# Norm sums one turn earlier, and first rows ahead of the rotary tables, in the projections of a hybrid attention layer

## What was changed

The `st` step of a ka or qa product is put into the turn that follows its own slot, where two turns were counted before. A new step `tab` stands in the list behind the six row steps of the first group; ScalarE's two sines and one exponential, and VectorE's table products, are done there and not ahead of the list. VectorE still works out the angles ahead of the list, and the two angle ranges now have a buffer each, so the second doesn't wait for the first sine.

```diff
         def stats():
             O.add("st", tag, s, t, b, u, n, O.use(6), O.nth("stg"))
-        O.later(2, stats)
+        O.later(1, stats)
...
     for fn in rows(0):
         fn()
         O.turn()
+    O.add("tab")
...
-        ang, nf, rr, tt_ = st.f32(512), st.f32(512), st.f32(512), st.f32(512)
+        ang, nf, tt_ = st.f32(512), st.f32(512), st.f32(512)
+        rrs = [st.f32(512) for _ in range(2)]
...
         def act_p(q, e):
-            for n, dst in enumerate((sin_tm, cos_tm)):
-                q.wait_ge(prep, prep_end[n])
-                e.activation(out=dst, in_=rr, func=AF.Sin).then_inc(trig_done, 1)
-            q.wait_ge(rb_in, 16)
-            e.activation(out=relb, in_=relb, func=AF.Exp).then_inc(rb_exp, 1)
             for t in plan_p:
                 k = t[0]
-                if k == "tt" and t[2] == 1:
+                if k == "tab":
+                    for n, dst in enumerate((sin_tm, cos_tm)):
+                        q.wait_ge(prep, prep_end[n])
+                        e.activation(out=dst, in_=rrs[n], func=AF.Sin).then_inc(trig_done, 1)
+                    q.wait_ge(rb_in, 16)
+                    e.activation(out=relb, in_=relb, func=AF.Exp).then_inc(rb_exp, 1)
+                elif k == "tt" and t[2] == 1:
...
             for n, shift in enumerate((0.0, PI / 2)):
-                q.wait_ge(trig_done, n)
+                rr = rrs[n]
...
-        def dve_p(q, e):
-            e.memset(ones1, 1.0).then_inc(con_ms, 1)
-            dve_trig(q, e)
+        def dve_tables(q, e):
             q.wait_ge(trig_done, 2)
...
+        def dve_p(q, e):
+            e.memset(ones1, 1.0).then_inc(con_ms, 1)
+            dve_trig(q, e)
             for t in plan_p:
                 k = t[0]
-                if k == "tt" and t[2] != 1:
+                if k == "tab":
+                    dve_tables(q, e)
+                elif k == "tt" and t[2] != 1:
```

## The program it belongs to

```python
xn = rms_norm(h, norm_mix_g)                    # over 1024 features
proj = einsum('bsd,de->bse', xn, w_in)          # 1024 -> 2592
qa, ka, va, c_q, c_kv, k_rope = split(proj, cuts)
qa = rms_norm(qa.reshape(b, s, 8, 64), qnorm_a_g)   # norm over each head's 64
ka = rms_norm(ka.reshape(b, s, 8, 64), knorm_a_g)
...
qb = apply_rope(rms_norm(rms_norm(c_q) @ w_uq), positions)   # sin and cos tables
kb = apply_rope(rms_norm(concat(rms_norm(c_kv) @ w_ukv, k_rope)), positions)
out = layer_tail(dilated_attention(qa, ka, va), causal_attention(qb, kb, vb))
```

## The kernel as it stood

| | |
|---|---|
| median of 3 runs | 1517.6 us |
| the profiled execution: time | 1519.35 us |
| its span on the slowest core | 1517.8 us (cores 1499.1 to 1517.8) |
| TensorE busy | 1276.9 us (84%) |
| ScalarE busy | 737.9 us (49%) |
| VectorE busy | 559.0 us (37%) |
| GpSimd busy | 333.8 us (22%) |
| TensorE busy from 0 to 38 us | 2.17 us |
| TensorE busy from 38 to 418 us, ten stretches of 38 us | 28.47 to 35.95 us in each |
| DMA busy share, windows 0 to 38, 38 to 76, 76 to 114 us | 0.99, 1.18, 0.27 |

### One profiled run, no edit

How to read it: one execution, slowest core, us unless ns; L and a number is a source line. 1 busy time by engine, 2 the same in 40 slices (tenths; PEclk the granted TensorE clock), 3 DMA queues, 4 the chain that set the end, 5 groups by cost and what they waited for, 6 DMA issues and landing times.

```text
span 1517.8 us, 23095 instructions; the slowest of 8 cores (1499.1 to 1517.8 us)
## 1 busy us (share of the span) xinstructions
PE 1276.9 (84%) x7064; PEld 604.1 (40%) x7064; DVE 559.0 (37%) x938; ACT 737.9 (49%) x1357; POOL 333.8 (22%) x344
## 2 busy tenths in 40 slices
PE   0988878889875678666699999688899999999998
PEld 0444444444432334333333333244444444444444
DVE  5544455554521136776611211135431330321321
ACT  2556566465545677555599999622320220310310
POOL 4152151331500135677221101122100000000000
PEclk9999999999987777777799999899999999999999
DMA  9925424332266632652385655099902102002001
GB/s 176 195 82 141 127 71 131 96 98 62 43 140 128 135 86 53 141 119 65 83 139 109 116 110 101 18 212 273 208 2 75 37 1 83 28 15 70 29 28 56
DMA packets 110359, 147.31 MB, mean 97 GB/s; under 512 B 39040, under 2 KB 83072, under 8 KB 109472
## 3 DMA queue, kind: packets, MB, share of 16 engines
q1 hardware_dynamic: 60096, 89.41, 20.6%
q0 software_dynamic: 25248, 26.06, 12.0%
q10 hardware_dynamic: 24896, 30.37, 8.7%
HBM read 130.03 MB, written 41.70 MB: 113 GB/s over the span
## 4 chain that ended last, share of the span: by engine, by line
PE 64%; ACT 8%; DMA 8%; issue 5%; DVE 4%; POOL 4%; SPq 3%; ACTq 2%; DVEq 0%; POOLq 0%
PE pp L902 15%; PE pp L912 15%; PE pp L833 9%; PE pp L868 8%; DMA h_d<-arena 4%; PE pp L700 4%; PE pp L686 4%; ACT arena L1052 3%; PE pp L708 3%; POOL arena L1430 2%; PE pp L772 2%; SPq L1522 1%; PE pp L675 1%; ACT arena L956 1%; PE pp L667 1%
## 5 line engine op out<-in xcount | busy, mean ns | idle before, releaser
L1052 ACT ACTIVATE arena<-pp,arena 128x1024 bf16<-128x1024 f32 (+7 forms) x384 | 296.9, 917 | 68.5 <-issue 36.4
L833 PE MATMUL pp<-arena 96*128 96x512 bf16 (+3 forms) x640 | 190.5, 366 | 52.1 <-ACT arena L1052 40.6
L1076 ACT ACTIVATE arena<-pp 128x512 f32<-128x512 f32 x128 | 76.4, 597 | 315.5 <-PE pp L902 313.8
L902 PE MATMUL pp<-arena 128*128 128x512 bf16 x1024 | 223.6, 381 | 0.0
L912 PE MATMUL pp<-arena 128*128 128x512 bf16 x1024 | 221.7, 379 | 0.0
L868 PE MATMUL pp<-arena 128*65 128x512 bf16 (+3 forms) x640 | 192.9, 371 | 14.0 <-DVE arena L1268 12.6
L1408 POOL TENSOR_TENSOR arena<-arena 64x512 bf16<-64x512 f32 x64 | 88.4, 1382 | 367.6 <-DMA arena<-rd_d 361.2
L902 PEld LDWEIGHTS pp<-arena 128*128 128x128 bf16 x1024 | 100.7, 98 | 122.0 <-issue 2.5
L912 PEld LDWEIGHTS pp<-arena 128*128 128x128 bf16 x1024 | 100.2, 98 | 120.8
L1312 DVE TENSOR_TENSOR arena<-arena 128x512 bf16<-128x512 f32 x128 | 88.6, 693 | 136.7 <-ACT arena L1076 136.7
L833 PEld LDWEIGHTS pp<-arena 96*128 96x128 bf16 x640 | 52.1, 100 | 167.0 <-issue 154.0
(11 more groups left out here) (143 smaller groups left out, 1454.2 us busy)
## 6 DMA issues: line engine op xcount, KB each, us to landing
arena<-xr SPq DMA_DIRECT2D x48, 512.0 KB, 6.3
arena<-w_ff POOLq DMA_DIRECT2D x16, 1024.0 KB, 17.4
arena<-rd_d SPq DMA_DIRECT2D x32, 256.0 KB, 3.9
h_d<-arena SPq DMA_DIRECT2D x16, 512.0 KB, 8.8
arena<-h_d SPq DMA_DIRECT2D x16, 512.0 KB, 3.5
out<-arena SPq DMA_DIRECT2D x16, 512.0 KB, 2.7
va_d<-arena SPq DMA_DIRECT2D x8, 520.0 KB, 5.0
vb_d<-arena SPq DMA_DIRECT2D x8, 520.0 KB, 8.1
```

The costliest lines, as they stand in the source:

```text
L833: mm = e.matmul(pairs[p][:, lo * 128:hi * 128], lhsT=P["K"][:, n * 128:(n + 1) * 128], rhs=P["Q"][:, lo * 128:hi * 128], start=True, stop= ...
L902: mm = e.matmul(ps[b], lhsT=W13[:, kk, f * 128:(f + 1) * 128], rhs=hnT4[:, c, kk, :], start=(kk == 0), stop=(kk == 7))
L1052: e.activation(out=pf[:, i0 * 128:1024], in_=pairs[p][:, i0 * 128:1024], func=AF.Exp, scale=rkB3[:, n, h:h + 1]).then_inc(e_done, 1)
L1076: e.activation(out=rl[n % 2], in_=ps[b], func=AF.Relu).then_inc(free[b], 1)
```

## Expected

TensorE was taken to bound the projections. New waits of 33 us, less 21 and 3 us of bank waits and 1 us at the start, gave 8 to 9 us of loss: 1526 us, range 1512 to 1539.

## Measured

New time over old: 1.0221, so slower.

The changed kernel is slower: 1.0221 times the time of before (95% interval 1.019 to 1.0252), beside 1517.4 us for the kernel before; 1517.4 x 1.0221 = 1551 us.

What follows compares the result with a forecast made beforehand.

Steps and rivals of the forecast that it cites:

- The direction: Whole kernel: slower at chance 0.63, within 0.2% at 0.17, faster by over 0.2% at 0.2.
- the balance of the norm sums: Projections: 33 us lost as TensorE waits for squares, against bank waits of 21 and 3 us that should go.
- 21 + 3 us of bank waits given back: Projections: banks come free a slot earlier; the two largest waits for the scaled product, 11.0 + 9.6 us, and some smaller go.
- its four were to fall into the wait for the weights: First group: the first four of 48 new sum waits cost nothing, as TensorE waits there for weights anyway.
- 0.85 us for each wait: Each norm sum: 0.10 us to the square, 0.60 for the square, about 0.15 from ScalarE's end to TensorE.
- A transposition fills some 0.5 us of the wait behind half of the qa products: Norm sums of qa: a transposition takes some 0.5 us off 8 of the waits.
- The banks give back 21 to 24 us: Projections: sums one turn earlier free banks a slot earlier; 21 us of large waits and 3 us of smaller go.
- The start is worth 1 us, not 14: First group: operands come some 14 us earlier, but qa weights land at 81.6 us, so only 1 us is gained.
- TensorE is the bound, busy 31 to 35 of every 38 us: Projections: TensorE sets the pace, and what it waits for adds straight to the end of the stage.
- The rival named: qa weights land earlier, start gives most of 14 us, idle time swallows a third of new waits: near 1505 us; faster 0.2.

## Review

### Why the prediction was wrong

**The main cause: TensorE waits for ScalarE's square at each of the 48 norm sums.** These are TensorE's sums of squares for the norms, one behind each of 32 ka and 16 qa products. A sum that directly follows its own product leaves TensorE idle while ScalarE squares, 56.3 us in all in the changed kernel. Two runs show it. With the sums moved and the tables left alone the kernel took 1555.4 us; with the changed kernel's order kept, but 40 of the 48 sums taking the square of the product before (which leaves out their own norms), it took 1510.2 us instead of 1551.

**The direction was right, the size was not.** Forecast were 1526 us (range 1512 to 1539) and a sum of 8 to 9 us; it became 34. The failed step is the balance of the norm sums, 33 us lost in new waits against 21 + 3 us of bank waits given back, and it failed at the qa products. Split by the forecast's own terms, the 28 ka sums behind the first group (its four were to fall into the wait for the weights) cost 28 x 0.85 = 23.8 us, less the 3 us of small bank waits, which went with ka's sums: 21 us. With ka's sums moved and qa's left, the kernel took 1537.0 us, 22 us more than with the tables moved alone. The qa sums were to cost 16 x 0.85 - 8 x 0.5 = 9.6 us and give 21 back, a gain of 11 us; with only them moved the kernel took 1526.7 us, 12 us more. The 23 us between are nearly all of the 25 us by which the forecast missed. Term by term:

- *0.85 us for each wait* was a little small. In the plainest ka case the idle row reads 0.94 us: from the square's end to the sum it is 0.25 us, where 0.15 had been read off a sum that waited for another step of ScalarE; why it is longer stays open. A step from sum to sum grew by more, from 1.94 to 3.05 us, by 1.11. Where ScalarE has other work first, a wait is up to 1.7 us. With only ka's sums moved its 32 sums waited 34.3 us; that the ka part came out near its forecast all the same is in part luck, as more small bank waits went with it (6.9 us with the tables alone) than the 3 us counted.
- *A transposition fills some 0.5 us of the wait behind half of the qa products* was wrong. It is that of an earlier qb product (each qa product stands behind a qb product). It does stand there, but the square is late: on ScalarE it stands behind the logarithm of the qb product's heads, and that behind a reduction on VectorE. With only qa's sums moved its 16 sums waited 21.1 us, where the forecast's terms give 9.6. With that logarithm put behind the square as well, these waits fell to 9.2 us, but the kernel took 1529.6 us all the same, as the transposition then waited 20.8 us. The Trainium skill, in "TensorE: Matmul & The Clock Gate" (section "Architectural detail: the array is 16x 32x32, not 1x 128x128"), calls the queues of ScalarE and VectorE strictly first in, first out; the trace agrees, with the product that the square reads ended at 432.83 us and the square started at 433.89 us, behind that logarithm.
- *The banks give back 21 to 24 us*, as a sum one turn earlier lets VectorE scale the product and free its PSUM bank earlier, was right as to the row and wrong as to the time. All 27.5 us of waits for the scaled product went, but in the qa stretch other waits took their place: the sums' own, and the transposition's, which rose by 7.4 us (2.2 to 9.6). The freed banks brought no faster pace: three steps from one qb product to the next took 17.15 us instead of 15.09, because the scaled product, the reduction, that logarithm, the square and the sum now wait for each other in a ring whose round took up to 5.94 us. With that logarithm put behind the square, the second and third step fell to 5.00 us each.
- *The start is worth 1 us, not 14* held. With the tables moved alone the kernel took 1515.0 us, 0.14% or 2 us less than before. The first transpose came at 16.6 us instead of 29.5, but the weights for qa landed at 83.4 us, and TensorE waited 6.8 us for them (8.3 us with the tables alone).
- *TensorE is the bound, busy 31 to 35 of every 38 us* is read a little narrowly: the stretches go from 28.47 to 35.95 us, and the lowest, from 190 to 228 us, holds qa products.

**The ledger.** Up to the first score product of the attentions the changed kernel lost 36.4 us, each kernel on its slowest core. Of it are 56.3 for the squares, less 27.5 for the banks, plus 7.4 for the transposition, plus 6.8 for the qa weights, less 12.8 at the start (the wait for the first rows, 35.8 to 23.0): 30.2 us. TensorE's own busy time in that stretch grew by 3.7 us (347.4 to 351.1), of which 1.7 is one product at the lower clock, told below. The last 2.5 us are in smaller rows.

The rival named, that the qa weights would land earlier once other transfers move and the start would give most of its 14 us, didn't come about: they landed 71.4 us after their issue, 69.6 us before.

### What to carry to other kernels

An in-order engine needs somebody else's work between a product and the step that depends on another engine's answer to it. One slot of distance here hid a round trip that costs 1.1 us of TensorE time each in the ka stretch; before taking such a slot away, read the round trip from rows (product's end, the other engine's start and end, the dependent weight load) and follow the queue of the other engine for what stands ahead. A bank wait that vanishes is a gain only if nothing else bounds that stretch, so price it by the step from one product to the next, not by the row of waits. Add up each stretch by itself: here one sum over both hid that the ka part was about right and the qa part had the wrong sign. And work brought forward into a time in which the transfers are full runs up against the last load.

### What the runs showed of the hardware

**The clock fell in the long wait for the weights.** In the changed kernel TensorE stood idle for 6.8 us in front of the qa weights, and then eight products took 3.57 us, where the same eight took 1.89 us in the kernel before, at 82.76 us, without a wait. After the 8.3 us wait of the run with the tables alone they took 3.57 us too. The granted clock of the stretches before, in and behind the wait of the changed kernel, and of the same products in the kernel before:

```profile
76.00:80.00 4.00, 0.85 (x7) 0.44 (x5) 0.00 (x0) 1.16 (x2) 2.40 (x3) 1.00 1.08 245
80.00:83.60 3.60, 0.00 (x0) 0.00 (x0) 0.00 (x0) 0.00 (x0) 1.29 (x3) 0.65 0.75 178
83.64:87.21 3.57, 3.57 (x8) 1.01 (x8) 0.00 (x0) 0.00 (x0) 0.00 (x0) 0.50 0.15 33
```

```profile
80.00:84.00 4.00, 4.00 (x23) 2.10 (x22) 1.01 (x1) 2.88 (x6) 0.33 (x1) 1.00 0.88 260
```

(The columns are the window, its length, busy time and instructions of TensorE, its weight loads, VectorE, ScalarE and GpSimd, then the granted clock, the transfers' share and GB/s.) The clock was at 1.00, fell while TensorE stood idle, and was at 0.50 for the eight products: the step between the two levels of 2.4 and 1.2 GHz, and 3.57 / 1.89 = 1.9 in their time. The Trainium skill, in "TensorE: Matmul & The Clock Gate" (section "What's actually happening"), names these two states, idle and busy, and the rows agree. The short waits, of 0.94 us and thereabouts, left the clock alone: from 449 to 458 us, with two of them, the granted clock was 1.00 and the ka products took 1.89 us.

**The last of several queued loads didn't come sooner when work came earlier.** Although rows, stores and products around it came earlier, the qa weights took 71.4 us to land from their issue (69.4 to 71.4 us over the eight cores), against 65.2 to 71.9 us over the cores before and 68.3 to 71.4 us with the tables alone. With the sums alone moved, where the first group's work comes later, they took 64.2 to 65.9 us. That the other transfers in the queues make this difference is not shown.
